# The tail of a mixer and mixture-of-experts layer: the gate multiplied in at the transposed rows, one step per chunk of the sum, another order of the last normalisation, and a flag read earlier

## The edit

VectorE takes the evacuation of the transposed rows over from ScalarE and multiplies it by `g2`. For each chunk of the sum one step is left, the residual sum, read straight from PSUM. The four residual sums of the second tile are put between the mean, the two halves of the normalisation and the end of the first tile. TensorE reads the flag into a register ahead of the first expert.

```diff
@@ ScalarE
-            for c in range(4):
-                for s in range(ST):
-                    act.wait_ge(sem("yt_t"), ST * c + s + 1)
-                    nc.scalar.activation(yt[:, s, BANK * c:BANK * (c + 1)], bank[s][:, :], ACT.Copy).then_inc(
-                        sem("yt_out"), 1)
             for tt in range(LT):
                 ln_moments(2 + tt, tt, lnt)
@@ VectorE
-            def normed(tt, dst, gain, bias, signals):
-                for i, signal in enumerate(signals):
+            def normed(tt, dst, gain, bias, signals, first=0):
+                for i, signal in enumerate(signals, first):
...
+            def scaled_rows(c):
+                cc = slice(BANK * c, BANK * (c + 1))
+                for s in range(ST):
+                    dve.wait_ge(sem("yt_t"), ST * c + s + 1)
+                    nc.vector.tensor_tensor(yt[:, s, cc], bank[s][:, :], g2r[:, cc], ALU.mult).then_inc(
+                        sem("yt_out"), 1)
+
+            def added(tt, c):
+                cc = slice(BANK * c, BANK * (c + 1))
+                dve.wait_ge(sem("ffn"), 4 * tt + c + 1)
+                nc.vector.scalar_tensor_tensor(x1[:, tt, cc], x1[:, tt, cc], ALPHA, bank[4 + c][:, :], ALU.mult,
+                                               ALU.add).then_inc(sem("ln_part"), 1)
+
+            for c in range(5):
+                if c < 4:
+                    scaled_rows(c)
+                if c:
+                    added(0, c - 1)
             dve.wait_ge(sem("ln2_in"), 32)
-            for tt in range(LT):
-                for c in range(4):
-                    cc = slice(BANK * c, BANK * (c + 1))
-                    dve.wait_ge(sem("ffn"), 4 * tt + c + 1)
-                    dst = lnt[:, tt, cc]
-                    V(nc.vector.tensor_tensor(dst, bank[4 + c][:, :], g2r[:, cc], ALU.mult), "ffn_out")
-                    V(nc.vector.scalar_tensor_tensor(x1[:, tt, cc], x1[:, tt, cc], ALPHA, dst, ALU.mult, ALU.add),
-                      "ln_part")
-                moments(2 + tt, tt)
-                deviation(2 + tt, tt)
-                normed(tt, x1[:, tt], ln2[:, 0], ln2[:, 1], ("done", "done"))
+            moments(2, 0)
+            added(1, 0)
+            deviation(2, 0)
+            normed(0, x1[:, 0], ln2[:, 0], ln2[:, 1], ("done",), first=0)
+            added(1, 1)
+            normed(0, x1[:, 0], ln2[:, 0], ln2[:, 1], ("done",), first=1)
+            added(1, 2)
+            added(1, 3)
+            moments(3, 1)
+            deviation(3, 1)
+            normed(1, x1[:, 1], ln2[:, 0], ln2[:, 1], ("done", "done"))
@@ TensorE
+            fullest = pe.value_load(starts[0:1, ROUNDS * N_EXPERTS:ROUNDS * N_EXPERTS + 1])
             pe.wait_ge(sem("xg_out"), KT)
...
-            with pe.If(pe.value_load(starts[0:1, ROUNDS * N_EXPERTS:ROUNDS * N_EXPERTS + 1]) > WIN):
+            with pe.If(fullest > WIN):
...
             def summed(tt, c):
                 if tt:
-                    pe.wait_ge(sem("ffn_out"), c + 1)
+                    pe.wait_ge(sem("ln_part"), 8 + c + 1)
```

More of the change, by code:

```diff
@@ L1514, in _ @@
                 expert(e)
+            dve.wait_ge(sem("window"), N_EXPERTS + 1)
             with dve.If(dve.value_load(starts[0:1, ROUNDS * N_EXPERTS:ROUNDS * N_EXPERTS + 1]) > WIN):
@@ L1517, in _ @@
                     expert(n)
-            dve.wait_ge(sem("ln2_in"), 32)
-            for tt in range(LT):
-                for c in range(4):
-                    cc = slice(BANK * c, BANK * (c + 1))
-                    dve.wait_ge(sem("ffn"), 4 * tt + c + 1)
-                    dst = lnt[:, tt, cc]
-                    V(nc.vector.tensor_tensor(dst, bank[4 + c][:, :], g2r[:, cc], ALU.mult), "ffn_out")
-                    V(nc.vector.scalar_tensor_tensor(x1[:, tt, cc], x1[:, tt, cc], ALPHA, dst, ALU.mult, ALU.add),
-                      "ln_part")
-                moments(2 + tt, tt)
-                deviation(2 + tt, tt)
-                normed(tt, x1[:, tt], ln2[:, 0], ln2[:, 1], ("done", "done"))
+                dve.wait_ge(sem("window"), ROUNDS * N_EXPERTS + 1)
+            def scaled_rows(c):
[14 more added lines that the diff above has]
+                    added(0, c - 1)
+            dve.wait_ge(sem("ln2_in"), 32)
+            moments(2, 0)
[9 more added lines that the diff above has]
+            normed(1, x1[:, 1], ln2[:, 0], ln2[:, 1], ("done", "done"))
         @block.tensor
```

## What the kernel has to compute

```python
def layer_norm(x, g, b, eps=LN_EPS):
    xc = x - jnp.mean(x, -1, keepdims=True)
    var = jnp.mean(xc * xc, -1, keepdims=True)
    return xc * lax.rsqrt(var + eps) * g + b

def moe(u, ...):                      # gates: two non-zero entries of 16 for each token
    for e in range(N_EXPERTS):
        hdn = jax.nn.silu(u @ w1[e]) * (u @ w3[e])
        out = out + gates[..., e:e + 1] * (hdn @ w2[e])
    return out
...
x = layer_norm(ALPHA * x + g1 * mix_l, ln1_g[l], ln1_b[l])
ffn_l = moe(x * (1.0 + sc2) + sh2, ...)
x = layer_norm(ALPHA * x + g2 * ffn_l, ln2_g[l], ln2_b[l])
```

## Baseline

| | |
|---|---|
| median of three runs (lowest to highest) | 1678.79 us (1678.5 to 1685.53) |
| the profiled execution: its own time, and its span | 1674.74 us, 1673.1 us |
| TensorE, matmul busy in the span | 1551.8 us (93%) |
| VectorE, ScalarE busy in the span | 617.6 us (37%), 263.5 us (16%) |
| last evacuation of the experts begins | 1614.83 us after the span's start |
| from 1650 to 1660 us: TensorE, VectorE, ScalarE busy | 6.50, 9.64, 2.10 us |
| from 1660 to 1673.1 us: TensorE, VectorE, ScalarE busy | 0.00, 6.31, 3.18 us |

### One profiled run, no edit

How to read it: one execution, slowest core, us unless ns; L and a number is a source line. 1 busy time by engine, 2 the same in 40 slices (tenths; PEclk the granted TensorE clock), 3 DMA queues, 4 the chain that set the end, 5 groups by cost and what they waited for, 6 DMA issues and landing times.

```text
span 1673.1 us, 47430 instructions
## 1 busy us (share of the span) xinstructions
PE 1551.8 (93%) x21620; PEld 1192.8 (71%) x21620; DVE 617.6 (37%) x947; ACT 263.5 (16%) x538; POOL 128.7 (8%) x189
## 2 busy tenths in 40 slices
PE   6889999999999996999999997699999999999986
PEld 3156446557855573899996443388999999999972
DVE  4745666652035659565653307400000000001005
ACT  2020000000032437112211003111001000000123
POOL 0002222220000014021200000000000000000000
PEclk9979999999999998799989998799999999999998
DMA  9989999994130000000004742259999999999931
GB/s 364 427 311 369 326 342 338 343 371 149 48 127 32 19 24 1 3 4 4 4 28 153 302 137 102 99 225 358 393 385 397 400 399 384 399 401 381 401 146 50
DMA packets 96220, 382.50 MB, mean 229 GB/s; under 512 B 12955, under 2 KB 45970, under 8 KB 67058
## 3 DMA queue, kind: packets, MB, share of 16 engines
q1 hardware_dynamic: 77524, 313.78, 48.1%
q0 software_dynamic: 18432, 67.12, 10.9%
q10 hardware_dynamic: 160, 0.05, 0.0%
HBM read 378.78 MB, written 2.13 MB: 228 GB/s over the span
## 4 chain that ended last, share of the span: by engine, by line
PE 85%; DVE 9%; DMA 3%; issue 2%; ACT 1%; SPq 0%; DVEq 0%; ACTq 0%
PE bank L2056 20%; PE bank L1584 16%; PE bank L1777 11%; PE bank L2087 10%; PE bank L1937 6%; PE bank L1587 5%; DMA arena<-in_mod_w_dram 2%; PE bank L1553 2%; PE bank L2032 2%; PE bank L1784 1%; PE bank L1700 1%; PE bank L1597 1%; PE bank L1638 1%; PE bank L2111 1%; PE bank L1649 1%
## 5 line engine op out<-in xcount | busy, mean ns | idle before, releaser
L2056 PE MATMUL bank<-arena 128*64 128x96 f32 x8192 | 345.9, 245 | 4.3 <-DVE arena L1495 2.1
L2056 PEld LDWEIGHTS bank<-arena 128*64 128x64 f32 x8192 | 343.6, 136 | 5.0 <-issue 5.0
L1584 PE MATMUL bank<-arena 128*128 128x512 f32 (+2 forms) x800 | 270.3, 500 | 1.3 <-ACT arena L745 1.3
L1584 PEld LDWEIGHTS bank<-arena 128*128 128x128 f32 (+1 forms) x800 | 151.3, 189 | 119.7 <-issue 108.9
L1777 PE MATMUL bank<-arena 64*64 64x32 f32 (+2 forms) x5952 | 209.0, 233 | 22.5 <-DVE arena L1241 10.4
L1777 PEld LDWEIGHTS bank<-arena 64*64 64x64 f32 x5952 | 203.9, 147 | 30.9 <-issue 12.1
L1048 DVE SCALAR_TENSOR_TENSOR arena<-arena 128x1024 f32<-128x1024 f32 x128 | 163.7, 1285 | 104.2 <-DMA arena<-in_mod_w_dram 103.7
L1501 DVE TENSOR_TENSOR arena<-arena,bank 128x192 f32<-128x192 f32 x32 | 11.3, 354 | 461.4 <-ACT arena L979 461.4
L2087 PE MATMUL bank<-arena 128*64 128x96 f32 x4096 | 173.2, 246 | 2.0 <-issue 2.0
L2087 PEld LDWEIGHTS bank<-arena 128*64 128x64 f32 x4096 | 171.1, 137 | 2.4 <-issue 2.4
L1937 PE MATMUL bank<-arena 128*128 128x512 f32 x256 | 111.9, 595 | 0.0
(11 more groups left out here) (316 smaller groups left out, 1158.2 us busy)
## 6 DMA issues: line engine op xcount, KB each, us to landing
arena<-in_exp_w_dram SPq DMA_DIRECT2D x192, 1024.0 KB, 6.7
arena<-in_mod_w_dram POOLq DMA_DIRECT2D x128, 512.0 KB, 6.4
arena<-in_mod_w_dram SPq DMA_DIRECT2D x16, 2048.0 KB, 10.2
arena<-in_w_in_dram SPq DMA_DIRECT2D x15, 2048.0 KB, 17.5
arena<-in_w_out_dram SPq DMA_DIRECT2D x12, 768.0 KB, 6.3
arena<-parked_rows SPq DMA_DIRECT2D x1, 4096.0 KB, 15.7
arena<-in_w_out_dram SPq DMA_DIRECT2D x4, 1024.0 KB, 4.8
arena<-in_mla_w_uq_dram SPq DMA_DIRECT2D x1, 3072.0 KB, 11.7
```

What stands on the lines that cost most here:

```text
L1584: last = nc.tensor.matmul(bank[n % 8][0:w, 0:t1 - t0], wring[g % 3][:, k, j:j + w], xT[:, k, t0:t1], start=(k == 0), stop=(k == KT - 1))
L2056: last = nc.tensor.matmul(bank[2 * (f // 2) + w][q, (f % 2) * WIN:(f % 2 + 1) * WIN], ering[(2 * (k // 4) + w) % 6][:, k % 4, f * P:(f + 1 ...
```

## Forecast, written ahead of the run

In the last 58 us TensorE was taken to bound the kernel until 1656.5 us, then VectorE. Savings of 3.5 + 1.2 - 0.1 = 4.6 us gave 1674.2 us, range 1669.8 to 1677.2 us.

## Timing with the edit

The kernel needs nearly the same time, 0.28% less.

The changed kernel took 1671.99 us (median of 17 runs, 1668.69 to 1677.97) against 1678.5 us of the kernel before (17 runs, 1670.47 to 1685.53). The ratio, which is not the quotient of these two medians (they are 6.5 us apart), is 0.9972 with a 95% interval of 0.9959 to 0.9985, that is 4.7 us less, between 2.5 and 6.9 us. The profiled execution took 1671.71 us and its span is 1670.0 us.

What follows compares the result with a forecast made beforehand.

Steps and rivals of the forecast that it cites:

- VectorE sets the end from TensorE's last sum on: Kernel's tail: from 1656.5 us VectorE bounds; its last residual sum ends near 1657.25 instead of 1660.71, saving 3.5 us.
- the second tile's sums inside the first normalisation: Tail: adding the second tile's first three chunks there lets the last residual sum begin when TensorE ends; saves 3.5 us.
- VectorE's evacuation hides behind TensorE: Tail, per chunk: VectorE's 3.6 us fit under TensorE's 5.2 us; only the first chunk's evacuation is exposed, 0.1 us lost.
- the early read of the flag saves 1.2 us: Gap of 4.18 us before the first transpose: reading early removes the load; 1.2 us saved, between 0.4 and 3.

## Review

### Why the prediction was right in size and wrong in one cause

The forecast was 4.6 us less. Measured were 4.7 us less (2.5 to 6.9), with medians of 1671.99 and 1678.5 us.

The main cause of the outcome: VectorE, which ended the kernel 13.53 us behind TensorE's last sum, now ends it 9.98 us behind, because the multiplication by g2 has left its work on the sums. With the evacuation by VectorE and the single step per chunk alone, the order of the tiles and the late flag kept, this stretch was 9.97 us.

- That VectorE sets the end from TensorE's last sum on, and that 3.5 us are to be had there: right. In the trace of the kernel before, VectorE began the eight steps of the second tile only 1.57 us before TensorE ended; in that of the changed kernel it waits 1.18 us for TensorE.
- That the second tile's sums inside the first normalisation bring it: this step failed. The new order alone, with two steps a chunk, brought 1.46 us (12.07 us behind the last sum), since VectorE still had two chunks' four steps to do when TensorE ended. The single step alone brought 3.56, and both together 3.55. Three residual sums of 0.7 us fit between the end of the first normalisation and TensorE's last sum; six steps do not.
- That VectorE's evacuation hides behind TensorE: right. TensorE has no pause from the second chunk's transposes to the last sum, and the one exposed evacuation costs 0.1 us more (a pause of 0.77 us for 0.68).
- That the early read of the flag saves 1.2 us: the term was mis-sized. The gap between the last evacuation of the experts and the first transpose went from 4.02 to 4.22 us down to 3.48 to 3.68, by 0.5 us. What the other 3.6 us are was not tried. The Trainium skill, "DMA: Bandwidth & Descriptors", section "Latency and other measured facts", gives some 600 ns as the floor of a `tensor_load`. The gap shrank by 0.5 us, somewhat less; no run here timed the load by itself, and for the gap the measurement decides. That the read costs nothing where it stands now is not shown either: in four traces with the early read the third to the fifteenth expert took 0.2 to 0.4 us more together than in four with the late one, and in a fifth with the early read they did not.
- The sum by what the runs showed: 3.55 + 0.5 - 0.1 = 4.0 us, inside the interval. That the forecast of 4.6 came closer to the measured 4.7 is luck: 0.7 us of it is the flag's term, which was too large, the clock was left out, and the interval is 4.4 us wide.
- What the prediction left out: TensorE's clock. In the first pair of traces the changed kernel ran the first two chunks' transposes and the first third of a sum at 0.50 of the clock and lost 2.86 us against the kernel before, so that its traced tail was only 1.5 us shorter. In eight traces this followed the evacuating engine, yet that engine's work does not cause it: when the kernel before was made to start its first transpose later, it lost about 2 us in the same way (11.51 us from the first transpose to the end of the first sum, instead of 9.46 to 9.72), and when the changed kernel was, its slow stretch got shorter and the same work took 9.87 us instead of 12.11 to 12.32. The fall came 549.54 or 549.55 us after the clock's last rise, which came ahead of the experts, in all ten traces. What counts is where the first transpose lies against it, and with VectorE's evacuation it lay behind it in every trace where nothing held it back: the first two experts had taken 1.3 us more there on average (70.1 to 70.6 against 68.9 to 69.5 us). Whether the change brings that is not shown.

What stays open: how often each kernel meets the long stretch in its timed executions, since of the clock in those only its mean over the whole execution is known. If it followed the change every time, the tail would gain about 1.5 us; the first interval (2.5 to 6.9 us less) excludes that as the whole gain, a second timing of the same two kernels (from 7.0 less to 1.2 more) does not. The timed runs can't separate the parts: the single step alone gave 0.9977 (0.9954 to 1.0001), the order alone 0.9993 (0.9975 to 1.0012), the flag alone 0.9994 (0.9966 to 1.0021); their sizes rest on the traces.

### What to carry to other kernels

Where an engine is behind at the end, count the steps that it still has when its supplier stops: taking one step per chunk out of it moved the end by 3.56 us, while rearranging the same steps moved it by 1.46 and added nothing on top. When a change is worth a quarter of a per cent, compare stages of the traces and not spans, and look at the clock's row before blaming a stage for its length. A suspected cost that comes with the change in every trace is not shown to be the change's own until one has tried to produce it without the change, and the change without it. That tells what the cost hangs on, here the place of the first transpose against the fall of the clock; whether the change puts the kernel into that place is a second question, and here it stays open.

### What the runs showed of the hardware that was not expected

The length of TensorE's slow stretch behind an idle gap jumped: 3.4 us where the first transpose had begun 0.04 to 0.38 us ahead of the fall, 10.2 us where it began 0.73 to 2.27 us behind it, 6.8 us where it began 3.02 us behind it. In the 10.2 us cases the engine worked, paused 0.7 to 0.8 us for the first evacuation, worked on, and only then got its clock back; in the 3.4 us cases the first chunk's transposes filled the stretch but for its last 0.4 us at most, and in the 6.8 us case they filled what followed the 3.02 us of idling but for 0.1 us. The same work, from the first transpose to the end of the first sum, took 9.46 to 12.32 us. That it is the pause which keeps the clock down was not tried.

The Trainium skill, "TensorE: Matmul & The Clock Gate", section "What's actually happening", says that the number of matmuls that run at the lower clock changes from run to run with the phase of the monitor behind the clock gate. These traces agree as to the phase: the first transpose began anywhere from 0.38 us ahead of the fall to 3.02 us behind it, while the fall kept to 549.54 or 549.55 us after the last rise, and the length of the slow stretch went with that. From run to run it did not change in the few traces of one kernel: 3.4 us in both of the kernel before, 10.2 us in all three of the changed one.
